# The convolution stage of a two-layer encoder trunk: units of the input projection in another order, and the taps divided anew among three engines

## What was changed

- The chunks of unit 3 (conv3) come before those of xq1; TensorE computes the four units one after another, then xq1, then values and scores.
- Chunks conv+1 and conv+2 are split (they were whole), with hn1 split into hn1H and hn1L for them; vals1b, split before too, is fetched third in the stage and split early. Three chunks are thus split at the start of the stage.
- Tile 4's 31 tap products go from VectorE to ScalarE, tile 7's from VectorE to GpSimd. VectorE keeps the products of tiles 0, 2 and 6 and all sums; the order of its work and of the sums is new.
- ScalarE's taps are cut at other places around sigmoids and copies; the split of out1+3 moves behind xo1's copy; the Exp table is loaded ahead of the split of out1+2.
- On TensorE three products of 128 x 512 with an unused result stand ahead of the wait for the probabilities (KEEP_UP); the variance product comes before `own_turn(0)` instead of after it.
- The chunks that go to extra slots, and the waits ahead of them, are renumbered.

```diff
@@ -58,6 +58,9 @@
 USES.insert([name for name, _, _ in USES].index("out1"), ("vals1b", 1, STORED["vals1"] + 1))
+_names = [name for name, _, _ in USES]
+_at, _to = _names.index("conv3"), _names.index("xq1")
+USES.insert(_to, USES.pop(_at))
 FIRST, STORE = {}, []
@@ -65,7 +68,7 @@
-WHOLE = list(range(FIRST["conv"], FIRST["conv3"] + 2)) + [FIRST["out1"], FIRST["out1"] + 1, FIRST["gu1"] + 1, FIRST["down1"] + 3]
+WHOLE = [FIRST["conv"]] + list(range(FIRST["conv"] + 3, FIRST["xq1"] + 2)) + [FIRST["out1"], FIRST["out1"] + 1, FIRST["gu1"] + 1, FIRST["down1"] + 3]
 SPLIT = [n for n in range(NCH) if n not in WHOLE]
@@ -78,29 +81,35 @@
 ROWS_END = FIRST["conv"] + 2
-AT_ROW0 = FIRST["conv"] + 16
-AT_BIAS = FIRST["conv"] + 20
-AT_MEM = FIRST["conv"] + 21
-AT_ROW2 = FIRST["conv"] + 24
-AT_ROW1 = FIRST["conv"] + 25
+AT_ROW0 = FIRST["conv"] + 21
+AT_BIAS = FIRST["conv"] + 17
+AT_MEM = FIRST["conv"] + 23
+AT_ROW2 = FIRST["conv"] + 20
+AT_ROW1 = FIRST["conv"] + 22
 AT_KEY = FIRST["conv"] + 26
...
-SLOT, _held = [], list(range(RAW))
-for _n in range(NCH):
+FETCHES = list(range(NCH))
+FETCHES.insert(FIRST["conv"] + 2, FETCHES.pop(FIRST["vals1b"]))
+SLOT, _held = [None] * NCH, list(range(RAW))
+for _n in FETCHES:
+    if _n == FIRST["out1"]:
+        _held.append(SLOT[FIRST["vals1b"]])
     if _n in ADDED:
...
             _slot = _held.pop(0)
-    _held.append(_slot)
-    SLOT.append(_slot)
+    if _n != FIRST["vals1b"]:
+        _held.append(_slot)
+    SLOT[_n] = _slot
 BEFORE = [max([m for m in range(n) if SLOT[m] == SLOT[n]], default=None) for n in range(NCH)]
...
 AHEAD = 3
+KEEP_UP = 3
@@ -117,7 +126,7 @@
-SUMS = (0, 2, 1, 4, 3, 5, 6, 7)
+SUMS = (0, 2, 1, 3, 5, 4, 6, 7)
 SUMMED = {r: i + 1 for i, r in enumerate(SUMS)}
@@ -407,7 +419,7 @@
-                    sp.wait_ge(c_sum, SUMMED[1])
+                    sp.wait_ge(c_sum, SUMMED[6])
                 if n == AT_BIAS:
@@ -416,7 +428,7 @@
-                    sp.wait_ge(c_sum, SUMMED[6])
+                    sp.wait_ge(c_sum, SUMMED[4])
                 if n == AT_ROW1:
@@ -435,7 +447,7 @@
             prior(3)
-            for n in range(2, NCH):
+            for n in FETCHES[2:]:
                 if n == 4:
@@ -491,7 +503,9 @@
                 pool.wait_ge(dw_turned, 1)
-                pool.wait_ge(c_prod_dve, 3)
+                pool.wait_ge(c_prod_dve, 2 if r == 5 else 3)
+                if r == 7:
+                    pool.wait_ge(c_sum, SUMMED[3])
                 w = slice(0, TAPS)
@@ -506,6 +520,7 @@
             products(5, rows_pool[:, :, :])
+            products(7, rows_act[:, 1, :, :])
@@ -718,8 +733,15 @@
             table_for(ACT.Sqrt)
+            hi(FIRST["conv"] + 1)
             square(MIX1)
+            for half in range(2):
+                ks = slice(4 * half, 4 * half + 4)
+                act.wait_ge(n_gain, 2 * MIX1 + half + 1)
+                A(hn1H[:, ks, :], hn1[:, ks, :], ACT.Copy).then_inc(unit_hi, 1)
             root(MIX1)
+            hi(FIRST["conv"] + 2)
+            hi(FIRST["vals1b"])
@@ -741,26 +763,30 @@
             unit_copy(0)
-            conv_taps(1, rows_act[:, 0, :, :], 0, 20)
+            conv_taps(1, rows_act[:, 0, :, :], 0, 15)
             unit_sigmoid(1)
-            conv_taps(1, rows_act[:, 0, :, :], 20, 26)
+            conv_taps(1, rows_act[:, 0, :, :], 15, 26)
             unit_copy(1)
             conv_taps(1, rows_act[:, 0, :, :], 26, TAPS)
-            conv_taps(3, rows_act[:, 1, :, :], 0, 16)
+            conv_taps(3, rows_act[:, 1, :, :], 0, 9)
             unit_sigmoid(2)
-            conv_taps(3, rows_act[:, 1, :, :], 16, 22)
+            conv_taps(3, rows_act[:, 1, :, :], 9, 20)
             unit_copy(2)
-            conv_taps(3, rows_act[:, 1, :, :], 22, TAPS)
+            conv_taps(3, rows_act[:, 1, :, :], 20, TAPS)
+            act.wait_ge(c_sum, SUMMED[2])
+            conv_taps(4, rows_dve, 0, 4)
+            unit_sigmoid(3)
+            conv_taps(4, rows_dve, 4, 12)
+            unit_copy(3)
+            conv_taps(4, rows_dve, 12, 26)
             act.wait_ge(chunk_done, FIRST["xq1"] + 2)
             A(halves[:, 0, :], ps[:, 6, :], ACT.Copy, scale=sm(RT, MIX1)).then_inc(xq_row, 1)
-            hi(FIRST["vals1b"])
+            conv_taps(4, rows_dve, 26, TAPS)
             act.wait_ge(xq_tr, 2)
...
                 A(xqT1[:, h, :], ps[:, 7, h * P + OWN:(h + 1) * P], ACT.Identity, bias=c1("xq1", h)).then_inc(xq_done, 1)
+            table_for(ACT.Exp)
             hi(FIRST["out1"] + 2)
-            unit_sigmoid(3)
-            unit_copy(3)
-            table_for(ACT.Exp)
             softmax_exp(1, OWN)
@@ -769,13 +795,13 @@
             A(probT1[:, :, :, :], ps[:, 0, :], ACT.Copy).then_inc(pt_copy, 1)
-            hi(FIRST["out1"] + 3)
             act.wait_ge(ln_cent, 1)
...
             A(xo1[:, :, 0:OWN], ps[:, 1, 0:XH * OWN].rearrange("p (h t) -> p h t", t=OWN), ACT.Copy).then_inc(xo_hi, 1)
+            hi(FIRST["out1"] + 3)
             act.wait_ge(ln_ms, 1)
@@ -1121,8 +1147,15 @@
             renew(6)
+            lo(FIRST["conv"] + 1)
             norm_gain(MIX1)
             mean(MIX1)
+            for half in range(2):
+                ks = slice(4 * half, 4 * half + 4)
+                dve.wait_ge(unit_hi, half + 1)
+                V.tensor_tensor(hn1L[:, ks, :], hn1[:, ks, :], hn1H[:, ks, :].bitcast(F32), ALU.subtract).then_inc(unit_lo, 1)
+            lo(FIRST["conv"] + 2)
+            lo(FIRST["vals1b"])
@@ -1147,18 +1180,10 @@
-            def own_tile(r, before):
-
-                if before is not None:
-                    dve.wait_ge(c_sum, SUMMED[before])
-                conv_products(r, rows_dve)
-                dve.wait_ge(c_prod_dve, r // 2 + 1)
-                V.reduce_sum(y[:, r, :], rows_dve[:, :, :], AX_X).then_inc(c_sum, 1)
-
-            def act_tile(r, src):
-
-                dve.wait_ge(c_prod_act, r // 2 + 1)
-                V.reduce_sum(y[:, r, :], src[:, :, :], AX_X).then_inc(c_sum, 1)
+            def tap_sum(r, src, produced):
+
+                dve.wait_ge(*produced)
+                V.reduce_sum(y[:, r, :], src, AX_X).then_inc(c_sum, 1)
@@ -1169,33 +1194,30 @@
             unit(0)
-            own_tile(0, None)
+            conv_products(0, rows_dve)
             unit_rows(1)
             unit(1)
-            own_tile(2, 0)
+            tap_sum(0, rows_dve[:, :, :], (c_prod_dve, 1))
+            dve.wait_ge(c_sum, SUMMED[0])
+            conv_products(2, rows_dve)
             unit_rows(2)
             unit(2)
-            act_tile(1, rows_act[:, 0, :, :])
-            own_tile(4, 2)
-            act_tile(3, rows_act[:, 1, :, :])
-            lo(FIRST["vals1b"])
-            dve.wait_ge(c_prod_pool, 1)
-            V.reduce_sum(y[:, 5, :], rows_pool[:, :, :], AX_X).then_inc(c_sum, 1)
+            tap_sum(2, rows_dve[:, :, :], (c_prod_dve, 2))
+            tap_sum(1, rows_act[:, 0, :, :], (c_prod_act, 1))
             unit_rows(3)
+            unit(3)
+            tap_sum(3, rows_act[:, 1, :, :], (c_prod_act, 2))
+            dve.wait_ge(c_sum, SUMMED[1])
+            conv_products(6, rows_act[:, 0, :, :])
+            tap_sum(5, rows_pool[:, :, :], (c_prod_pool, 1))
+            tap_sum(4, rows_dve[:, :, :], (c_prod_act, 3))
+            add_bias(0, 6)
             softmax_max(1, OWN)
-            unit(3)
-            add_bias(0, 6)
-            dve.wait_ge(c_sum, SUMMED[4])
-            conv_products(6, rows_dve)
-            dve.wait_ge(c_sum, SUMMED[3])
-            conv_products(7, rows_act[:, 1, :, :])
+            tap_sum(6, rows_act[:, 0, :, :], (c_prod_dve, 3))
+            add_bias(6, 7)
             dve.wait_ge(s_exp, 2 * XH)
             V.reciprocal(small[0:OWN, ERCP:ERCP + XH], small[0:OWN, ESUM:ESUM + XH]).then_inc(s_rcp, 1)
-            dve.wait_ge(c_prod_dve, 4)
-            V.reduce_sum(y[:, 6, :], rows_dve[:, :, :], AX_X).then_inc(c_sum, 1)
-            add_bias(6, 7)
-            dve.wait_ge(c_prod_dve, 5)
-            V.reduce_sum(y[:, 7, :], rows_act[:, 1, :, :], AX_X).then_inc(c_sum, 1)
+            tap_sum(7, rows_act[:, 1, :, :], (c_prod_pool, 2))
             add_bias(7, 8)
@@ -1615,28 +1637,38 @@
-            for j in range(3):
-                if j >= 2:
-                    pe.wait_ge(c_glu, j - 1)
-                for c in range(2):
-                    whole_rows(CONV[j] + c, c, j % 2)
-                    if j and c == 0:
-                        unit_turn(j - 1)
+            def split_rows(n, c, bank):
+
+                pe.wait_ge(unit_lo, c + 1)
+                for kk in range(4):
+                    ready(n, kk)
+                    k = 4 * c + kk
+                    ins = exact(ps[:, bank, :], (hn1H[:, k, :], hn1L[:, k, :]), part(n, kk), k == 0, k == KT - 1)
+                ins.then_inc(chunk_done, 1)
+
+            whole_rows(CONV[0], 0, 0)
+            split_rows(CONV[0] + 1, 1, 0)
+            split_rows(CONV[1], 0, 1)
+            unit_turn(0)
+            whole_rows(CONV[1] + 1, 1, 1)
+            pe.wait_ge(c_glu, 1)
```

(25 more changed lines are left out.)

## The computation

```python
hn = rmsnorm(x, norm_mix_g[1])
proj = hn @ b_w_in + b_b_in                 # 1024 -> 1024 (a) + 1024 (gate) + 512 (xq)
a, gate = split(proj[..., :2048], 2)
u = a * sigmoid(gate)
y = depthwise_causal_conv(u, dw_w, taps=31) + dw_b
yn = (y - mean(y)) * rsqrt(var(y) + EPS) * ln_g + ln_b
m_out = silu(yn)
kv = rmsnorm(mem) @ xattn_w_kv[1]
x_out = softmax(xq @ kv_k.T * 128**-0.5) @ kv_v
x = x + concat([m_out, x_out]) @ w_out[1]   # then the gated FFN, then the final norm
```

## Baseline

| | |
|---|---|
| median of three runs | 491.36 us (490.82 to 510.89) |
| the profiled execution, its own time | 490.51 us |
| its span, first to last instruction, core 6 | 489.0 us |
| all cores' spans | 487.9 to 489.0 us |
| PE / VectorE / ScalarE / GpSimd busy | 460.5 / 366.9 / 305.9 / 18.2 us |
| HBM read | 125.49 MB |
| convolution stage (first f32 product to last bias) | 322.3 to 374.4 us of the span |
| SyncE's last weight issue; weights all landed; ScalarE splits the last chunk | 444.3; about 465; 472.9 us |

### Profiler output for the unedited kernel

One profiled execution on the slowest core, in us unless ns is written; L12 is line 12 of the kernel. 1 busy time (PEld: TensorE's weight loads), 2 busy tenths in 40 slices (PEclk: granted clock), 3 DMA queues, 4 the chain that ended last, 5 costly groups with the idle time before them and its releaser, 6 DMA issues.

```text
span 489.0 us, 6693 instructions; the slowest of 8 cores (487.9 to 489.0 us)
## 1 busy us (share of the span) xinstructions
PE 460.5 (94%) x2218; PEld 363.8 (74%) x2218; DVE 366.9 (75%) x368; ACT 305.9 (63%) x379; POOL 18.2 (4%) x35
## 2 busy tenths in 40 slices
PE   1799999999999999999999999999996999999994
PEld 1588888888899899897788888854456566877772
DVE  2879665755487677967999988515987767999993
ACT  3654368533433546829977776427837586999962
POOL 0007100000000000000000000000210000000001
PEclk9999999999999999999999999999997799999998
DMA  8999079420099644599999999999999999999901
GB/s 231 329 335 322 3 218 320 151 87 0 9 306 334 233 153 170 184 300 342 348 342 347 344 345 308 338 347 340 294 312 314 316 319 338 338 287 352 332 9 21
DMA packets 17953, 126.18 MB, mean 258 GB/s; under 512 B 1984, under 2 KB 2112, under 8 KB 3072
## 3 DMA queue, kind: packets, MB, share of 16 engines
q1 hardware_dynamic: 17920, 125.76, 77.9%
HBM read 125.49 MB, written 0.26 MB: 257 GB/s over the span
## 4 chain that ended last, share of the span: by engine, by line
PE 72%; issue 11%; DVE 7%; ACT 6%; DMA 3%; SPq 0%; DVEq 0%; ACTq 0%
PE ps L1300 17%; PE ps L1302 16%; PE ps L1301 16%; PE ps L1614 4%; ACT wH L523 4%; DMA raw<-weights 3%; PE ps L1453 2%; PE ps L1306 2%; PE ps L1307 2%; PE ps L1699 2%; PE ps L1409 1%; PE ps L1320 1%; DVE lo_more L864 1%; DVE rows_dve L1148 1%; DVE wL L864 1%
## 5 line engine op out<-in xcount | busy, mean ns | idle before, releaser
L864 DVE TENSOR_TENSOR wL<-raw,wH 128x2048 fp32r<-128x2048 f32 x68 | 154.6, 2288 | 15.4 <-ACT wH L523 10.5
L523 ACT ACTIVATE wH<-raw 128x2048 fp32r<-128x2048 f32 x68 | 129.8, 1916 | 27.2 <-PE ps L1302 14.8
L864 DVE TENSOR_TENSOR lo_more<-raw_more,wH 128x2048 fp32r<-128x2048 f32 x32 | 73.0, 2285 | 6.9 <-ACT wH L523 6.9
L523 ACT ACTIVATE wH<-raw_more 128x2048 fp32r<-128x2048 f32 x32 | 61.1, 1914 | 2.4 <-PE ps L1302 2.4
L1300 PE MATMUL ps<-wH,hnH 128*128 128x512 f32 x96 | 38.3, 399 | 0.1
L1301 PE MATMUL ps<-wH,hnL 128*128 128x512 f32 x96 | 37.4, 390 | 0.0
L1300 PE MATMUL ps<-wH,hfH 128*128 128x512 f32 x88 | 35.4, 402 | 0.4 <-DVE lo_more L864 0.3
L1306 PE MATMUL ps<-wH,hf 128*128 128x512 f32 x84 | 34.4, 410 | 0.8 <-DVE hf L896 0.2
L1301 PE MATMUL ps<-wH,hfL 128*128 128x512 f32 x88 | 34.4, 391 | 0.0
L1614 PE MATMUL ps<-raw,hn 128*128 128x512 f32 x72 | 32.0, 594 | 0.0
L1302 PE MATMUL ps<-wL,hnH 128*128 128x512 f32 x80 | 31.2, 390 | 0.0
(11 more groups left out here) (288 smaller groups left out, 970.6 us busy)
## 6 DMA issues: line engine op xcount, KB each, us to landing
raw<-weights SPq DMA_DIRECT2D x79, 1024.0 KB, 13.2
raw_more<-weights SPq DMA_DIRECT2D x35, 1024.0 KB, 11.7
bias_rows<-rows SPq DMA_DIRECT2D x2, 1024.0 KB, 14.4
xrow<-xw SPq DMA_DIRECT2D x3, 512.0 KB, 13.6
mrow<-mem SPq DMA_DIRECT2D x1, 1024.0 KB, 21.7
x<-xw SPq DMA_DIRECT2D x1, 512.0 KB, 3.4
fin_row<-rows SPq DMA_DIRECT2D x1, 512.0 KB, 13.5
out<-res SPq DMA_DIRECT2D x1, 256.0 KB, 2.9
```

What stands on the lines that cost most here:

```text
L523: A(wH[:, i % HI, :], raw_slots[SLOT[n]], ACT.Copy).then_inc(hi_ready, 1)
L864: V.tensor_tensor(lo_slots[SLOT[n]], raw_slots[SLOT[n]], wH[:, i % HI, :].bitcast(F32), ALU.subtract).then_inc(lo_ready, 1)
```

## On the chip

Run time went down by 0.96%.

| | before | after |
|---|---|---|
| median of five runs | 491.00 us | 486.37 us (484.8 to 487.31) |
| ratio | | 0.9904, 95% interval 0.9878 to 0.9929 |
| span of the profiled execution | 489.0 us | 485.6 us |
| spans of its eight cores | 487.9 to 489.0 us | 481.8 to 485.6 us |

The kernel is 4.6 us faster, by less than 2%, inside the range that was forecast, but only two thirds of the 7 us. The cores, which had agreed within 1.1 us, now lie up to 3.8 us apart, and the slowest sets the time.

The account below looks back on a forecast made before the run. A relay between engines was taken to bound the convolution stage: bias 5.4 us earlier, output products about 6.5, clock 1 us more, splits costing 0.5, net about 7 us carried to the end. Forecast 484 us, range 480 to 488.5.

Parts of the forecast that it names:

- the range that was forecast: Whole kernel: 480 to 488.5 us around 484 us, with chance 0.80 of staying within 2%.
- the 7 us: Whole kernel: net gain of about 7 us, won in the convolution stage and carried to the end.
- a gate 11.4 us earlier: Convolution stage: with unit 3 straight behind unit 2, its gate comes at 349.7 instead of 361.12 us.
- a bias 5.4 us earlier: End of the convolution: the last bias lands at about 369 instead of 374.43 us.
- VectorE's queue of sums: Behind unit 3's gate: VectorE's queued work runs from 349.7 to about 369 us, so not all 11.4 us are kept.
- The relay between the engines: Convolution stage: bound by the hand-over from TensorE's product to VectorE's and ScalarE's work, not by any one engine's work.
- Output products about 6.5 us earlier: Behind the last bias: the output products start about 6.5 us earlier.
- the next chunks' splits: Behind the output products: splits of the next chunks crowd in and cost 0.5 us.
- Bringing the variance product ahead of the turning of the residual's rows: Layer norm: the variance product ahead of own_turn takes out 1.7 us.
- the 1 us counted: Output products: fillers may keep TensorE's clock up, worth up to 2.6 of 9.46 us, counted as 1 us.
- The step that failed: Last stages: paced by splitting, they carry about 7 us to the end; last weights land over 7 us before use.
- The rival: Convolution stage: ScalarE's taps and early splits delay gates, late slot releases starve fetches; 502 us, chance of slower 0.03.

## Afterwards

### Why the prediction was right, and the step of it that failed

**The main cause.** The kernel got faster because the fourth unit's product no longer stands behind the query chunks and the attention's scores. Its gate came 11.3 us earlier (361.2 to 349.9 us) and the last bias of the convolution 6.0 us earlier. With the fourth unit put back behind the two query chunks, and all else of the change kept, the kernel was 7.0 us slower (517.39 against 510.43 us, both with 4 MB less to fetch, on a chip of lower clock) and no faster than the kernel before (516.48 there). The forecast had this: a gate 11.4 us earlier, a bias 5.4 us earlier, the difference held back by VectorE's queue of sums.

**What was right.** The relay between the engines bounded the stage. Over the eight cores the first gate-up product came 4.6 to 8.0 us earlier, 6.9 on the average, where the sum said 7. Output products about 6.5 us earlier were forecast, 4.3 to 6.5 were measured; the next chunks' splits were to cost 0.5 us, and from the first `mixed` product to the first gate-up product the time rose from 12.63 to 13.17 us on core 7.

**What was right only in sum.** Bringing the variance product ahead of the turning of the residual's rows was to take 1.7 us out of the layer norm, of which 1.1 would reach the output products. The stretch from the last bias to the output products took 6.15 us before and 6.29 after, on the six cores that kept their clock. The output products stand behind both instructions in either order, so the exchange cannot start them earlier. And the three filler products run from 366.87 to 369.66 us on core 7; TensorE takes its instructions in order, and the mean that the last bias releases at 368.53 starts only at 370.24, behind the fillers and the transposed probabilities. What the fillers cost shows in a run with two tiles' tap products back on VectorE, on a chip of lower clock, whose bias lands after the fillers: there the stretch took 4.69 us, against 6.29 with the bias inside them, both at a clock of 1.00. So the exchange gave nothing ahead of the output products, and the fillers cost about 1.6 us there.

Against it the clock gave more than the 1 us counted, so that two misses made up for each other and the sum at the gate-up products came out by luck in part. Before, TensorE was granted 0.50 of its clock from the last bias to the output products on all eight cores (it fell behind a first idle stretch, 2.10 us on cores 6 and 7, at about 372 and 373 us), and 0.72 to 0.84 from there to `mixed`. After, it was granted 1.00 in both on six cores, but 0.90 and 0.86 on core 0, and 0.83 and 0.75 on core 4. The stretch from the output products to `mixed` fell from between 7.8 and 9.1 us to 6.5 on the six, with 7.5 and 8.7 on the two. That the fillers kept the clock up is likely: with the order of the units taken back, or the taps, the clock from bias to output products stayed at 0.69 to 1.00 on a chip where the kernel without any of the change had 0.50 on all cores. They were not tried alone.

**The step that failed** is the last one: that the last stages, paced by splitting, carry the 7 us to the end, as the last weights land over 7 us ahead of their use. The margin was that large on only three cores. Before the change the weights were all in at 464.8 to 467.2 us and the last split began at 471.8 to 472.9, which leaves 5.1 to 7.4 us by core, 6.4 on core 6 and 7.0 on core 7. And it is a margin to be spent: with the gain at the gate-up products the last split would move to about 465.2 us (an estimate: 471.86 less 6.7 on core 7, 472.92 less 7.7 on core 6), and the weights landed at 466 to 470 us, on seven cores 0.5 to 5.2 us later than before, for which no cause is shown. The stream was busy all the time (DMA share 0.99 to 1.00 on core 7 from 300 to 460 us, before and after, at 333 and 332 GB/s on the average), so slots that came free earlier made the queue longer (issue to landing 33 us instead of 20) and not the landing earlier. The Trainium skill (HBM Reference, "Specifications (TRN2)") gives a core about 358 GB/s when both cores of a pair stream; the stream here runs 7% under that. What held it there no run shows.

What it cost can be read core by core in the profiled execution. From the first gate-up product to the end every core took 86.7 to 86.8 us before the change. After the change the core that got there last (core 4, at 397.0 us) waited 0.9 us for weights and still took 86.7. Core 0, at 395.8 us, took 87.9. Of the six that got there at 394.0 to 394.6 us five took 87.7 to 88.8, and core 7 took 91.1. The wait for weights so takes 1.0 to 2.1 us from six cores and 4.4 us from core 7. On core 7 one of the 16 DMA engines was at work until 470 us, 3 us longer than on core 6; why it lagged is not shown. A chunk is in when all its parts are, as the Trainium skill says (DMA: Bandwidth & Descriptors, "Why a DMA increments its semaphore by 16 and not by 1": the engines of one transfer finish independently); the trace agrees.

The slowest core is the time, so the scatter counts in full, and the stream is not all of it. Core 4 lost to its clock instead: it ended at 483.7 us with nearly no wait for weights, only 5.3 us under the 489.0 of before. So of the forecast 7 us about 1.7 were missing on core 4, mostly through its clock, and core 7, at 485.6 us, took 1.9 more for its late weights, which leaves the 3.4 us between the two profiled executions; the medians lie 4.6 apart. With 4 MB less to fetch no core waited for weights, and a core whose clock was up again took 86.7 us, but on chips whose lower clock had also brought the cores there later, this one 14 us behind core 7; the two reasons were not told apart, so the 1.0 to 4.4 us are read from the traces and not from a run.

**A small loss nobody counted.** The stage began 0.5 us later on the average of the cores (322.7 instead of 322.2 us). On core 7 VectorE's half of the first early split runs from 317.98 to 320.26 us, ahead of the gain product of the norm that all units wait for.

**The rival** said that ScalarE's added taps would hold back the gates, and late slot releases the weights: 502 us. ScalarE was never behind at the gates: the fourth sigmoid began 0.1 us after VectorE's gate ended (350.68 and 350.77 us on core 7), and VectorE was idle 0.68 us until it had the result. Weights were waited for, but because the splits came earlier and not because the releases came late.

### What to carry to other kernels

A slack that a trace shows (here data in 5.1 to 7.4 us before use) is the most that a speed-up upstream can pass through before the transfers become the limit; compare it with the forecast gain and, on a stream whose share is already near 1, cap the gain with it. Take landing and use from the same core, and then the core with the smallest margin. In a relay of engines, first ask in which order the producer delivers: here moving one product ahead of work that nobody was waiting for carried the gain, and on the chips of lower clock sharing out the consumer's work bought nothing visible on top of it. Filler products stand in an in-order queue: place them where the next real product is not ready before they end.

### What the runs showed of the hardware

- Two engines' elementwise products exclude each other. With tap products of two tiles back on VectorE, its product of 128 x 1984 with two operands in SBUF took 5.20 us instead of 2.22 when it was issued 1.06 us into GpSimd's 4.17 us product: it ended 2.1 us after GpSimd did, so it stood still meanwhile. It was 4.6 to 5.2 us on all 16 cores of two chips. VectorE's reductions of the same size took 2.21 us beside GpSimd's product of 4.13 to 4.18 us. The Trainium skill (SBUF — State Buffer, "Terms") says of the port pair that the two share that "the loser fully blocks, it doesn't share bandwidth"; the trace agrees.
- The granted clock in dense work differed between the chips. From the start of the stage to the fourth gate the chip of the result granted 1.00 on every core, two others 0.84 to 0.91, a fourth 0.81 to 0.93. The kernel before took 491.0 us on the first, 516.5 and 517.9 us on the two, 529.4 us on the fourth.
- In the kernel before, TensorE idled 2.10 us, did two short groups of small products and idled 1.8 to 2.1 us again; from the first or the second idle stretch on it was granted the lower of its two clock levels, 0.50 of full, for 10 us on core 7 and 13 us on core 6; the 16 output records took 6.5 us to the next product at 1.00 and up to 9.1 us where the clock averaged 0.72.
- The last chunk of a saturated queue does not land at once: for 1 to 4 us one or two of the 16 DMA engines are still at work (25 to 49 GB/s), and how long differs from core to core.
